# In the prompt attention of a one-core decoder step, TensorE transposes the job two slots back ahead of the value products instead of behind them

## The diff under test

Two statements in TensorE's slot change places. The transposes of job j-2 are issued right after the fill of slot j, and the value products of the batch that ended with job j-5 follow them. The work, the buffers, the waits of each piece and the orders of the other engines stay as they are.

```diff
                         score(j)
                     if 0 < j < len(pieces):
                         fill.multiply(pe, pieces[j])
+                    if 2 <= j < NJ + 2:
+                        turn(j - 2)
                     if j - LATE in ends_at:
                         values(ends_at[j - LATE])
-                    if 2 <= j < NJ + 2:
-                        turn(j - 2)
```

## The computation

```python
def _masked_softmax(s, mask):
    s = jnp.where(mask, s.astype(jnp.float32), -jnp.inf)
    m = jnp.max(s, axis=-1, keepdims=True)
    m = jnp.where(jnp.isfinite(m), m, 0.0)
    p = jnp.exp(s - m)
    return p / jnp.maximum(jnp.sum(p, axis=-1, keepdims=True), 1e-30)
...
    s_c = jnp.einsum('btghd,bngd->bghtn', q, k_c) * scale + bias_c
    p_c = _masked_softmax(s_c, dist_c >= 0)
    o_c = jnp.einsum('bghtn,bngd->btghd', p_c.astype(v_c.dtype), v_c)
...
    o_s = jnp.einsum('bghtkl,bgtkld->btghd', p_s.astype(v_g.dtype), v_g)
...
    s = jnp.einsum('btgd,bsgd->bghts', q, k) * (NSA_HEAD_DIM ** -0.5) + bias
    p = _masked_softmax(s, mask)
    return jnp.einsum('bghts,bsgd->btghd', p.astype(v.dtype), v)
...
def _nsa_gate_merge(pr, o_c, o_s, o_w):
    B, T = o_c.shape[:2]
    g = jax.nn.sigmoid(pr['nsa_gate'].reshape(B, T, 3, NSA_KV_HEADS, NSA_HPG, 1))
    o = g[:, :, 0] * o_c + g[:, :, 1] * o_s + g[:, :, 2] * o_w
```

## The kernel as it stood

| what | value |
|---|---|
| time, median of 3 runs | 2007.1 us (2004.84 to 2007.99) |
| profiled execution: its own time, its span | 2001.43 us, 1999.8 us |
| PE busy over the span | 1908.1 us (95%) |
| VectorE (DVE), ScalarE (ACT) busy over the span | 1152.9 us (58%), 755.8 us (38%) |
| transposes (line 1514) | 544, the first at 388.9 us, the last at 713.2 us |
| value products of S and W (line 1537) | 1056 and 528 by operands, 396.2 to 717.4 us |

### One profiled run, no edit

One profiled execution on the slowest core, in us unless ns is written; L12 is line 12 of the kernel. 1 busy time (PEld: TensorE's weight loads), 2 busy tenths in 40 slices (PEclk: granted clock), 3 DMA queues, 4 the chain that ended last, 5 costly groups with the idle time before them and its releaser, 6 DMA issues. The chain is left out here.

```text
span 1999.8 us, 38535 instructions
## 1 busy us (share of the span) xinstructions
PE 1908.1 (95%) x15309; PEld 1376.0 (69%) x15309; DVE 1152.9 (58%) x2171; ACT 755.8 (38%) x1286; POOL 214.6 (11%) x415
## 2 busy tenths in 40 slices
PE   6899988899999989999999999999999999999997
PEld 5786655577777765666667666666886786687686
DVE  5340144567888855552416545675855774674586
ACT  5332212356666633623322333243323323322341
POOL 2300032333222100010021210000000000000000
PEclk9999999999999999999999999999999999999999
DMA  8712354412111031031120673111121121122112
GB/s 229 196 53 70 131 179 131 129 54 66 45 35 33 24 87 37 22 105 47 31 81 14 186 234 102 32 33 53 43 64 54 33 74 43 33 64 64 43 43 98
DMA packets 200046, 154.67 MB, mean 77 GB/s; under 512 B 10337, under 2 KB 185606, under 8 KB 199818
## 3 DMA queue, kind: packets, MB, share of 16 engines
q1 hardware_dynamic: 190090, 137.43, 23.4%
q0 software_dynamic: 4416, 10.57, 1.9%
q10 hardware_dynamic: 5376, 4.39, 0.7%
HBM read 125.18 MB, written 31.33 MB: 78 GB/s over the span
## 5 line engine op out<-in xcount | busy, mean ns | idle before, releaser
L227 PE MATMUL ps<-hH,wH 128*128 128x352 f16 x816 | 166.6, 313 | 4.1 <-DVE wL L177 2.6
L299 PE MATMUL ps<-hH,wH 128*128 128x352 f16 x480 | 151.6, 316 | 16.0 <-ACT cmpT L311 13.1
L227 PE MATMUL ps<-hH,wL 128*128 128x352 f16 x816 | 166.8, 313 | 0.0
L227 PE MATMUL ps<-hL,wH 128*128 128x352 f16 x816 | 166.8, 313 | 0.0
L2928 PE MATMUL ps<-arena,wH 128*128 128x264 f16 x1024 | 157.1, 276 | 1.5 <-DVE wL L3070 1.5
L299 PE MATMUL ps<-hL,wH 128*128 128x352 f16 x480 | 151.3, 315 | 0.0
L299 PE MATMUL ps<-hH,wL 128*128 128x352 f16 x480 | 151.3, 315 | 0.0
L2907 PE MATMUL ps<-hH,wH 128*128 128x352 f16 x720 | 146.6, 313 | 1.7 <-DVE wL L3064 1.7
L2907 PE MATMUL ps<-hL,wH 128*128 128x352 f16 x720 | 146.6, 313 | 0.0
L2907 PE MATMUL ps<-hH,wL 128*128 128x352 f16 x720 | 146.6, 313 | 0.0
L206 DVE SCALAR_TENSOR_TENSOR wL<-w,wH 128x1024 f16<-128x1024 f32 x28 | 34.5, 1233 | 184.6 <-ACT wH L199 184.6
(11 more groups left out here) (479 smaller groups left out, 4128.6 us busy)
## 6 DMA issues: line engine op xcount, KB each, us to landing
w<-in_mlp_w SPq DMA_DIRECT2D x64, 512.0 KB, 4.2
w<-in_w_in SPq DMA_DIRECT2D x36, 512.0 KB, 5.0
hH<-gates SPq DMA_DIRECT2D x24, 528.0 KB, 4.0
gates<-cmpT SPq DMA_DIRECT2D x20, 528.0 KB, 3.0
paw<-in_w_in SPq DMA_DIRECT2D x13, 512.0 KB, 4.8
hL<-in_w_branch SPq DMA_DIRECT2D x24, 256.0 KB, 4.3
arena<-xTd SPq DMA_DIRECT2D x8, 528.0 KB, 7.1
fxn<-in_x_prompt SPq DMA_DIRECT2D x8, 512.0 KB, 5.2
```

What stands on the lines that cost most here:

```text
L227: ins = nc.tensor.matmul(k.ps[:, 3 * parity + c, 0:CH], w[:, kt, :], x[:, kt, c * CH:(c + 1) * CH], start=(kt == 0 and x is inH and w is w ...
L299: ins = k.nc.tensor.matmul(k.ps[:, self.bank, 0:CH], w[:, i % 2, kt, :], x[:, kt, c * CH:(c + 1) * CH], start=(m == 0), stop=(m == 3 * KD ...
```

## Timing with the edit

The edit cost 0.57% of the run time.

The change makes the kernel slower. The median of 6 runs is 2019.8 us (2014.31 to 2021.45) against 2007.21 us for the kernel before; the ratio is 1.0057, with a 95% interval of 1.0038 to 1.0076, that is 11 us or a little more.

The account below looks back on a forecast made before the run. The prediction took TensorE to bound the stage, busy 323.25 of 332 us. From 2007.1 us it took off 1 us of gain and added 2 us of new waits, about 2008 us, with a range of 2002.5 to 2014 us.

Parts of the forecast that it names:

- 8.75 us of idle time: Attention stage: TensorE is busy 323.25 of 332.00 us, so it can gain no more than the rest, much at the ends.
- an earlier copy-out: All the change can bring: ScalarE waits 89.4 us for transposes, VectorE 50.6 us for ScalarE's copy, but neither is the limit.
- The gain taken: Attention stage: 1 us taken off the time, out of TensorE's small idle time.
- the way it could end on the other side: Bank late by some 0.2 us in each of 80 slots with value products: 16 us, 2023 us; slower by over 0.2%: 0.26.
- 2 us of new waits: Ahead of the transposes: they ask for their bank sooner, without value products hiding the latency; 2 us of small waits added.
- one pair of slots of query tile 6: Low half ends at 645.05 us, transposes begin at 646.18 us; the 1.13 us margin is about the value products' time.
- this wait: In two of five slots with value products, ScalarE's copy waits for that slot's products, which free its buffer; limits the gain.

## Looking back

### Why the prediction was wrong

The forecast was no change, 2008 us within 2002.5 to 2014; the time is 2019.8 us, a ratio of 1.0057 to the kernel before.

**The cause.** With the transposes moved ahead, the low halves that free the two PSUM banks come too late for the next transposes, and TensorE, which was nearly without gaps, stands still ahead of them: 13.9 us over the attention stage where it was 2.8 us, as the starts of its matmuls show. The stage grew from 331.6 to 342.4 us. Two things make the banks late. (The nine jobs of a group are numbered from 0, the C job, to 8, the last W job.)

- In two of nine slots ScalarE's copy of the S job waits for the value products of the same slot, which free its target buffer. These products now end the slot. ScalarE came to wait 41.8 us for them, in 29 places. With a third target buffer this wait is gone and the stage is 336.0 us: 6.4 of the 10.8 us.
- One slot of nine scores a C job, in 0.2 us where the scores of a W job take about 0.55 us in the late tiles (638.96 to 639.51 us in the trace). This slot transposes job 7, and TensorE comes for the bank before ScalarE's copy and then VectorE's low half of the job ahead have freed it. The value products used to cover the difference. The slot of job 5 is alike but for the scores of an S job, 0.75 us in tile 6. With the third buffer its transposes wait 1.0 us in all and those of job 7 5.5 us: over the eight groups of tiles 4 to 7 that is 0.56 us a slot, about the 0.55 us by which the scores are shorter. With the third buffer, putting the old order back in this slot alone brought the stage from 336.0 to 331.6 us: the other 4.4 us. The whole kernel then stood at 0.9995 (0.9968 to 1.0021) of the time before.

What these two leave, 1.2 us in query tiles 4 to 7, is made up by the tiles ahead, which the change makes faster. The shares depend on the order in which the two are taken: without the third buffer, putting this slot back is worth 7.4 us, since its own late copy goes with it.

**What held.** That TensorE bounds the stage, that it had at most 8.75 us of idle time to give back, and that an earlier copy-out is worth little: ScalarE's wait for transposes did fall from 89.4 to 49.2 us, VectorE's for the copy from 50.6 to 32.5 us, and the stage was not shorter for it. The gain taken, 1 us, was near: the four early query tiles, whose jobs need only one bank each, ran 1.0 us faster (129.4 us after 130.4). The mechanism of the loss was named too: the transposes ask for their bank sooner, and the value products had hidden the wait. So was the way it could end on the other side, with 16 us of late banks.

**The step that failed** is the size of that term: 2 us of new waits, where the starts of TensorE's matmuls show 13.9 - 2.8 = 11.1 us. It was read from one pair of slots of query tile 6, whose margin of 1.13 us from the low half to the transposes just about equalled the value products, and "near zero" was then taken for all.

The slots differ. That pair belongs to job 2. By the same reading, job 7 of the same tile has a margin of 0.28 us in the trace of before (634.57 - 634.29), where the value products take 1.05 us. Over the eight late groups, counted from the end of the low half that frees the first of the two banks, job 7 has 0.54 us of margin and 1.10 us of value products, that is 0.57 us too little in each, 4.6 us in all, while the other four kinds of slots with value products have 0.1 to 0.3 us to spare on average. So the trace of before already held this part of the loss, which measured 5.8 us.

In two of nine slots the copy itself is put off behind the value products; the prediction saw this wait, but counted it only as a limit to the gain, not as something that delays the bank of the next job. In one of nine, that of job 7, the slot is shorter by about 0.35 us than one with the scores of a W job, and that was not looked at. Where a margin is near zero on average, the shorter slots are below it, and here the late starts were not made up elsewhere: 11.1 us of them made the stage 10.8 us longer.

**The rivals.** VectorE's order, which combines the value products before it makes the low half, looked guilty: its wait for value products rose from 7.8 to 29.1 us. With the two exchanged in the changed kernel the stage was 345.2 us, longer still, and the ratio 1.0074 (1.0048 to 1.0101), as VectorE then waits 70.8 us for ScalarE's copy. Beside the third buffer the exchange took 2 us off the stage, but the transposes of job 7 still waited 4.7 of 5.5 us, and in tile 6 VectorE stands idle 0.46 us for ScalarE's copy ahead of the low half that they wait for. That VectorE as a whole can't keep up is ruled out as well: with the slot of job 7 alone put back to the old order, and two target buffers, the stage was 335.0 us, and the wait did not move to another slot.

**How the profile shows it.** PE busy over the whole span rose from 1908.1 to 1915.8 us in the slower kernel, and its share of 95% did not move; the late stretch (630 to 680 us: 49.90 down to 47.28 us busy) and the starts ahead of the transposes show the loss. The Trainium skill (Perfetto Trace Analysis, section Identifying the Most-Contended Engine) says that the busy share of matmuls is no good measure of how near TensorE is to its limit; here the share of the span does not tell the two kernels apart. The Trainium skill (Perfetto Trace Analysis, section Optimization Strategy) says that the same gap repeating on the engine that should be saturated can mean that there are too few buffers for the next tile. The third buffer bears this out for 6.4 of the 10.8 us; for the rest no buffer was added, only the order put back.

**What stays open.** Why the loss begins at query tile 4 fits the code, where S and W jobs then need both PSUM banks, but no run isolates it. What VectorE's order is worth beside the third buffer (2 us in one trace of each) is within the spread of the times. The length of the stage comes from one trace of each kernel, and the two runs with the slot of job 7 put back were on another chip than the other four experiments, each timed against the kernel before on its own chip. The times alone set the third buffer apart from the change (1.0013 against 1.0057, intervals that don't meet), but not the old order in the slot of job 7 beside the buffer (0.9995 against 1.0013); that share rests on the traces. What causes the waits that are left with both, such as 1.4 us ahead of job 0, was not tested.

### What to carry to other kernels

In a software pipeline, work that stands ahead of a wait hides that wait: before moving it behind, compute the margin for each kind of slot, the shortest above all, not for a typical one. If the moved work also frees a buffer for another engine, its new end is when that engine's copy can start; follow that copy on to the resource which the bounding engine asks for next. And look at the gaps ahead of one instruction line on the bounding engine, by slot, since its busy share can stay put while it loses time.
